# Output norm with its sums of squares on 16 rows, and a recurrence normaliser from one square

**Trace summary.** One profiled execution on the slowest core, in us unless ns is written; L12 is line 12 of the kernel. 1 busy time (PEld: TensorE's weight loads), 2 busy tenths in 40 slices (PEclk: granted clock), 3 DMA queues, 4 the chain that ended last, 5 costly groups with the idle time before them and its releaser, 6 DMA issues.

```text
span 1993.0 us, 28789 instructions
## 1 busy us (share of the span) xinstructions
PE 1772.9 (89%) x12004; PEld 1486.2 (75%) x12004; DVE 947.4 (48%) x1669; ACT 610.6 (31%) x834; POOL 187.4 (9%) x336
## 2 busy tenths in 40 slices
PE   4899988999767788999989998989986687899998
PEld 3799987776434466999979998967754354699998
DVE  2443342484676434433453332436756654344442
ACT  2433331043221323333343332211423133244331
POOL 0000003500034000000000000062003220000000
PEclk8899999898777889999989999999987688999999
DMA  9465465422011562655535565463200127425452
GB/s 315 147 200 190 143 190 161 131 89 66 6 46 33 176 191 86 212 190 169 170 127 190 191 199 171 133 185 101 95 24 25 39 81 231 137 85 170 133 161 71
DMA packets 260314, 272.06 MB, mean 137 GB/s; under 512 B 10860, under 2 KB 255058, under 8 KB 260184
## 3 DMA queue, kind: packets, MB, share of 16 engines
q1 hardware_dynamic: 247308, 250.50, 39.4%
q0 software_dynamic: 12000, 19.63, 3.8%
q10 hardware_dynamic: 876, 0.09, 0.0%
HBM read 264.68 MB, written 5.50 MB: 136 GB/s over the span
## 4 chain that ended last, share of the span: by engine, by line
PE 78%; DVE 15%; ACT 3%; DMA 2%; issue 1%; SPq 1%; DVEq 0%; ACTq 0%
PE bank L801 16%; PE bank L803 15%; PE bank L802 15%; PE bank L902 9%; PE bank L1308 4%; PE bank L1027 3%; PE bank L730 2%; PE bank L1209 1%; DVE sq L2236 1%; PE bank L761 1%; DMA ring<-in_w_ada_dram 1%; DVE big L1873 1%; PE bank L748 1%; DVE big L1953 1%; DMA ring<-in_w_ffn_out_dram 1%
## 5 line engine op out<-in xcount | busy, mean ns | idle before, releaser
L803 PE MATMUL bank<-hT_r,ring_r 128*128 128x320 f32 x1408 | 437.5, 311 | 0.0
L803 PEld LDWEIGHTS bank<-hT_r,ring_r 128*128 128x128 f32 x1408 | 267.6, 190 | 0.0
L801 PE MATMUL bank<-hT_r,lat_pages_r 128*128 128x320 f32 x704 | 220.7, 314 | 14.3 <-DVE gates_r L1645 14.1
L1628 DVE TENSOR_TENSOR ring_r<-ring,lat_pages_r 128x2048 fp32r<-128x2048 f32 (+1 forms) x68 | 151.3, 2229 | 170.3 <-ACT lat_pages_r L1339 170.3
L803 PE MATMUL bank<-big_r,ring_r 128*128 128x320 f32 x704 | 219.3, 311 | 0.0
L802 PE MATMUL bank<-gates_r,lat_pages_r 128*128 128x320 f32 x704 | 218.8, 311 | 0.0
L902 PE MATMUL bank<-hT,ring 128*128 128x320 f32 x736 | 210.8, 446 | 8.3 <-DVE hT L1641 8.3
L902 PEld LDWEIGHTS bank<-hT,ring 128*128 128x128 f32 x736 | 143.6, 197 | 68.1 <-issue 13.4
L1339 ACT ACTIVATE lat_pages_r<-ring 128x2048 fp32r<-128x2048 f32 (+1 forms) x68 | 126.5, 1862 | 149.0 <-DMA ring<-in_w_ffn_out_dram 62.0
L801 PEld LDWEIGHTS bank<-hT_r,lat_pages_r 128*128 128x128 f32 x704 | 133.6, 190 | 22.8 <-issue 20.0
L801 PE MATMUL bank<-hT_r,conv_r 128*128 128x320 f32 x352 | 112.2, 319 | 24.3 <-DVE ring_r L1628 16.0
(11 more groups left out here) (511 smaller groups left out, 3164.0 us busy)
## 6 DMA issues: line engine op xcount, KB each, us to landing
ring<-in_w_ffn_in_dram SPq DMA_DIRECT2D x88, 1024.0 KB, 5.7
ring<-in_w_ada_dram SPq DMA_DIRECT2D x40, 1024.0 KB, 6.2
sqk<-in_w_ada_dram SPq DMA_DIRECT2D x32, 1024.0 KB, 7.4
ring<-in_w_ffn_out_dram SPq DMA_DIRECT2D x32, 1024.0 KB, 6.0
ring<-in_w_in_dram SPq DMA_DIRECT2D x20, 1024.0 KB, 5.6
ring<-in_w_ffn_out_dram SPq DMA_DIRECT2D x16, 768.0 KB, 6.4
lat_pages<-in_cache_mla_latent_dram POOLq DMA_DIRECT2D x128, 64.0 KB, 2.1
ring<-in_w_out_dram SPq DMA_DIRECT2D x8, 1024.0 KB, 11.0
```

What stands on the lines that cost most here:

```text
L801: mm(out, w_h, x_h, start=start, stop=False)
L803: return mm(out, w_l, x_h, start=False, stop=stop)
L1628: go(v.tensor_tensor(slot_r(n, nk, 256), slot(n, nk, 256), w_hi_r[(w * FT + i) % HI][:, 0:nk].bitcast(F32), ALU.subtract), w_low)
```

**Timings so far.**

| what | value |
|---|---|
| time, median of 3 runs | 1995.06 us (1989.88 to 1995.41) |
| the profiled execution | 1994.64 us |
| its span | 1993.0 us |
| mean granted clock of TensorE, as a share of full speed | 0.92 |
| PE busy | 1772.9 us (89%) |
| DVE busy | 947.4 us (48%) |
| ACT busy | 610.6 us (31%) |
| chain that ended last, by engine | PE 78%, DVE 15%, ACT 3%, DMA 2% |
| stretch 652 to 725 us (output norm, layer 0): PE, DVE, ACT busy | 57.96, 33.90, 26.45 of 73.00 us, clock 0.85 |
| stretch 1625 to 1698 us (output norm, layer 1): PE, DVE, ACT busy | 56.90, 33.83, 26.63 of 73.00 us, clock 0.87 |
| stretch 1512 to 1526 us (RG-LRU normaliser, layer 1): PE, DVE, ACT busy | 4.55, 8.80, 7.89 of 14.00 us, clock 0.72 |
| ACT table loads at the roots of the model-wide norms (L1357) | 4 of 1.283 us each |

**Computes.**

```python
# RG-LRU: the factor in front of the input
log_a = -LRU_C * r * jax.nn.softplus(-lam)
a = jnp.exp(log_a)
bterm = jnp.sqrt(-jnp.expm1(2.0 * log_a)) * (i * xb)

# after the four groups: 16 heads of 64 channels
y = jnp.concatenate([y_a, y_b, y_c, y_d], axis=-1).reshape(b, L, N_OUT_HEADS, HEAD_DIM)
y = rms_norm(y, w['out_norm'].reshape(N_OUT_HEADS, HEAD_DIM)).reshape(b, L, D_MIX)
x = x + g2 * (y @ w['w_out'])
```

**Patch.**

1. Output norm: TensorE sums chunk after chunk into one bank, chunk k giving rows 2k and 2k + 1, until 16 rows hold the mean squares of the 16 heads (the selector carries the 1/64). ScalarE takes one root with the epsilon as bias, VectorE one reciprocal of 16 x 320, and TensorE spreads each head's row over 64 partitions with a broadcast column of the identity (two products a chunk, `out_spread`). VectorE scales a chunk straight from the bank. The 64 sample columns of chunks 6 and 7, which come last, go through a small copy of the same steps on 4 rows (`out_last`).
2. RG-LRU: the normaliser is formed as (1 + a * a) * tanh(z), which needs no reciprocal.
3. ScalarE is told to load the square root's table ahead of the squares of each model-wide norm.

```diff
@@ -179,7 +179,9 @@
-        headsel = sb("headsel", 48)
+        selectors = sb("selectors", 64)
+        headsel, headsum = selectors[:, 0:48], selectors[:, 34:64]
@@ -279,6 +281,8 @@
         invs = carve(big, M0, 5, T)
+        root3 = sqx[:, 0]
+        root4 = carve(sq, T, NB * TS)
         mtok = carve(sq, 0, 2, T)
@@ -448,14 +452,14 @@
...
-"on_pe": 5, "on_root": 5, "on_inv": 5, "on_scaled": 5
+"on_pe": 12, "on_root": 2, "on_inv": 2, "on_scaled": 10
...
@@ -1243,16 +1247,41 @@
-            def out_norm(n):
-                pe.wait_ge(*due(on_sq, n + 1))
-                if n:
-                    pe.wait_ge(*due(on_inv, n))
-                k0, c0, c1 = BATCH[n]
-                for k in range(k0, k0 + 2):
-                    ins = mm(bank[2 + k % 2][:, c0:c1], c("ones64"), sqx[:, k, c0:c1], start=True, stop=True)
+            def out_sums():
+                for n in range(4):
+                    pe.wait_ge(*due(on_sq, n + 1))
+                    k0, c0, c1 = BATCH[n]
+                    for k in range(k0, k0 + 2):
+                        ins = mm(bank[2][0:16, c0:c1], headsum[:, 14 - 2 * k:30 - 2 * k], sqx[:, k, c0:c1],
+                                 start=k == 0, stop=k == 7)
                 ins.then_inc(on_pe, 1)
+            def out_spread(k):
+                pe.wait_ge(*due(on_inv, 1))
+                if k >= 2:
+                    pe.wait_ge(*due(on_scaled, k - 1))
+                c1 = T if k < 6 else TP
+                for r in range(2):
+                    ins = mm(bank[2 + k % 2][64 * r:64 * r + 64, 0:c1], c("ident", 16)[:, 2 * k + r:2 * k + r + 1].to_broadcast([16, 64]),
+                             root3[0:16, 0:c1], start=True, stop=True)
+                ins.then_inc(on_pe, 1)
+            def out_last():
+                pe.wait_ge(*due(on_sq, 5))
+                pe.wait_ge(*due(on_scaled, 8))
+                for k in (6, 7):
+                    ins = mm(bank[2][0:4, 0:NB * TS], headsum[:, 26 - 2 * k:30 - 2 * k], sqx[:, k, TP:T], start=k == 6, stop=k == 7)
+                ins.then_inc(on_pe, 1)
+                pe.wait_ge(*due(on_inv, 2))
+                for k in (6, 7):
+                    for r in range(2):
+                        row = 2 * (k - 6) + r
+                        ins = mm(bank[3 if k == 6 else 2][64 * r:64 * r + 64, P:P + NB * TS],
+                                 c("ident", 4)[:, row:row + 1].to_broadcast([4, 64]), root4[0:4], start=True, stop=True)
+                    ins.then_inc(on_pe, 1)
@@ -1263,25 +1292,30 @@
             soft_spread(2)
-            out_norm(0)
+            out_sums()
             ada_pair(10)
...
             value(2)
-            out_norm(1)
+            out_spread(0)
+            out_spread(1)
             value_taken(2)
...
             ada_pair(12)
-            out_norm(2)
+            out_spread(2)
+            out_spread(3)
             turn(7)
...
             score(7)
-            out_norm(3)
+            out_spread(4)
+            out_spread(5)
             ada_pair(14)
+            out_spread(6)
             soft_turn(3)
...
             soft_spread(3)
+            out_spread(7)
             ada_pair(16)
@@ -1293,10 +1327,10 @@
             ins.then_inc(mla_pe, 1)
-            out_norm(4)
+            out_last()
             ada_turn(l, 17, ada_rows_mix[:, 1], 1, 2 * ADA_FFN)
-            pe.wait_ge(*due(on_scaled, 5))
+            pe.wait_ge(*due(on_scaled, 10))
             for m in range(KD):
@@ -1397,6 +1431,8 @@
                             high(0, i, l + 1)
+                    if mp == 3:
+                        ac.preload_act_table_set("sqrt_and_others")
                     if w == 0 or l + 1 < depth:
@@ -1536,7 +1573,7 @@
             ac.wait_ge(*due(lru_dve, 1))
-            o.go(f(lm, lm, ACT.Sqrt, scale=2.0), lru_act)
+            o.go(f(lm, lm, ACT.Sqrt), lru_act)
             att_copy(2)
@@ -1562,8 +1599,11 @@
             def on_sqrt(n):
-                ac.wait_ge(*due(on_inv, n + 1))
-                o.go(f(batch(sqx, n), batch(sqx, n), ACT.Sqrt), on_root)
+                ac.wait_ge(*due(on_pe, 1 if n == 0 else 10))
+                if n == 0:
+                    o.go(f(root3[0:16], bank[2][0:16, 0:T], ACT.Sqrt, bias=eps[0:16]), on_root)
+                else:
+                    o.go(f(root4[0:4], bank[2][0:4, 0:NB * TS], ACT.Sqrt, bias=eps[0:4]), on_root)
@@ -1575,13 +1615,11 @@
             att_copy(6)
-            on_sqrt(1)
             ada_copy_mix(11)
...
             att_copy(7)
-            on_sqrt(2)
             ada_copy_mix(13)
@@ -1590,10 +1628,10 @@
             soft_copy(3)
-            on_sqrt(3)
             ada_copy_mix(17)
             on_square(4)
-            on_sqrt(4)
+            on_sqrt(1)
+            ac.preload_act_table_set("sqrt_and_others")
             for k in range(KD):
@@ -1760,8 +1798,9 @@
                 go(v.memset(eps, EPS))
-                do(v.memset(headsel[:, :], 0.0))
+                do(v.memset(selectors[:, :], 0.0))
                 go(v.tensor_copy(headsel[:, 16:32].rearrange("p (h n) -> p h n", h=2), bview(c("rows64"), 8)))
+                go(v.tensor_scalar(headsum[:, 14:16], c("rows64"), 1.0 / 64, None, MUL))
                 go(v.memset(csT[:, KD * NQ:P], 0.0), c_taken)
@@ -2099,9 +2138,8 @@
             ve.wait_ge(*due(lru_act, 2))
-            do(v.tensor_scalar(lm, lt, 1.0, None, ADD))
-            do(v.reciprocal(lm, lm))
-            do(v.tensor_tensor(lm, lm, lt, MUL), lru_dve)
+            do(v.tensor_tensor(lm, la, la, MUL))
+            do(v.scalar_tensor_tensor(lm, lm, 1.0, lt, ADD, MUL), lru_dve)
             do(v.tensor_tensor(lb_, li, cv[:, 6:8], MUL))
@@ -2228,44 +2266,45 @@
             def invert(n):
-                k0, c0, c1 = BATCH[n]
-                ve.wait_ge(*due(on_pe, n + 1))
-                for k in range(k0, k0 + 2):
-                    go(v.tensor_scalar(sqx[:, k, c0:c1], bank[2 + k % 2][:, c0:c1], 1.0 / 64, EPS, MUL, ADD))
-                o.settle()
-                go(v.reciprocal(sqx[:, k0:k0 + 2, c0:c1], sqx[:, k0:k0 + 2, c0:c1]), on_inv)
-            def scale(n):
-                k0, c0, c1 = BATCH[n]
                 ve.wait_ge(*due(on_root, n + 1))
-                for k in range(k0, k0 + 2):
-                    x = hT[:, k, c0:c1]
-                    go(v.scalar_tensor_tensor(x, x, col("out_norm", k), sqx[:, k, c0:c1], MUL, MUL),
-                       on_scaled if k > k0 else None)
+                x = root3[0:16] if n == 0 else root4[0:4]
+                go(v.reciprocal(x, x), on_inv)
+            def scale(k):
+                ve.wait_ge(*due(on_pe, k + 2))
+                x = hT[:, k, 0:T if k < 6 else TP]
+                go(v.scalar_tensor_tensor(x, x, col("out_norm", k), bank[2 + k % 2][:, 0:T if k < 6 else TP], MUL, MUL), on_scaled)
+            def scale_last(k):
+                ve.wait_ge(*due(on_pe, k + 5))
+                x = hT[:, k, TP:T]
+                go(v.scalar_tensor_tensor(x, x, col("out_norm", k), bank[3 if k == 6 else 2][:, P:P + NB * TS], MUL, MUL), on_scaled)
...
             invert(0)
+            scale(0)
+            scale(1)
             soft_values(2)
-            scale(0)
-            invert(1)
             att_inv(6)
             att_scores(6)
-            scale(1)
-            invert(2)
+            scale(2)
+            scale(3)
             att_inv(7)
-            scale(2)
+            scale(4)
+            scale(5)
             att_scores(7)
             soft_max(3)
+            scale(6)
             soft_row(3)
             soft_less(3)
-            invert(3)
+            scale(7)
             soft_values(3)
-            scale(3)
             ve.wait_ge(*due(mla_pe, 12))
             do(v.tensor_copy(hT[:, 6:8, TP:T], bank[7][:, 0:128].rearrange("p (j n) -> p j n", j=2)), mixed)
-            invert(4)
-            scale(4)
+            invert(1)
+            scale_last(6)
+            scale_last(7)
             ada_mod(l, 40, 72, 1, NADA)
...
             half_gate(2)
```

More of the change, by code:

```diff
@@ L450, in trunk @@
                "ssd_pe": 7, "att_t": 8, "att_k": 32, "soft_pe": 16, "lru_pe": 2, "group_used": 4, "hg_pe": 9,
-               "hg_bc": 8, "on_pe": 5, "wo_done": KD, "squared": 24, "root_ready": 3, "ssd_act": 6, "h_prompt": 24,
+               "hg_bc": 8, "on_pe": 12, "wo_done": KD, "squared": 24, "root_ready": 3, "ssd_act": 6, "h_prompt": 24,
                "h_high": 8, "w_high": 2 * FT, "silu_done": 2 * KF, "act_high": 2 * KF, "mla_act": 2, "mla_root": 2,
                "win_act": 10, "silu_conv": 1, "prob_act": 8, "att_tc": 8, "att_sq": 32, "att_rk": 8, "soft_act": 8,
-               "lru_act": 3, "on_sq": 5, "on_root": 5, "ssd_act_in": 3, "xn_ready": 12, "h_sample": 12,
+               "lru_act": 3, "on_sq": 5, "on_root": 2, "ssd_act_in": 3, "xn_ready": 12, "h_sample": 12,
                "h_lowered": 8, "w_low": 2 * FT, "gu_used": 2 * KF, "act_lowered": 2 * KF, "fo_used": 2 * KD,
@@ L457, in trunk @@
```

(2 more changed lines are left out.)

**Predicted.** The prediction took TensorE as busy for 89% of the span but idle in both changed places. Its terms, 8 + 5 + 1.5 = 14.5 us saved, gave 1980.5 us, range 1971 to 1990.

**Effect.** Run time went down by 1.1%.

| | before | after |
|---|---|---|
| time, median | 1995.06 us (9 runs, 1987.68 to 2002.97) | 1970.83 us (9 runs, 1967.26 to 1982.69) |
| ratio after / before | | 0.9894, 95% interval 0.9869 to 0.9919 |
| the profiled execution, its span | 1994.64, 1993.0 us | 1967.89, 1966.2 us |
| PE, DVE, ACT busy | 1772.9, 947.4, 610.6 us | 1773.0, 904.7, 611.5 us |

The kernel became faster by 1.1%: the ratio times 1995.06 us is 1973.9 us, 21 us less. VectorE lost 43 us of work in the whole run, and TensorE's total is unchanged.

What follows compares the result with a forecast made beforehand.

Steps and rivals of the forecast that it cites:

- the term of the output norm: Output norm: 9.7 us of waits removed against 6 to 8 us more TensorE work; 2.5 us a layer, 5 us.
- The normaliser's reciprocal stands in the chain: RG-LRU stretch: the 4.16 us reciprocal goes, two passes of 0.83 us replace three; 4 us a layer, 8 us.
- ScalarE stood at a root behind the long reciprocals: Output norm, before the score products: ScalarE's root waited for 4.17 us reciprocals; nearly all of 7.9 us goes.
- 6 to 8 us more TensorE work a layer: Output norm: block of sums grows 3.5 to 5 us; sixteen spreading products take 4 to 9 us for 3.5.
- About 1 us less VectorE work near the end: Output norm, near its end: about 1 us less VectorE work, counted as gain beside the 9.7 us of waits.
- The early table loads: Three or four norms: loading the table early hides part of 1.283 us at each; 1 to 2 us.
- DMA is near its limit where the last tiles are read: Reads of the last conditioning tiles: DMA is near its limit, but the tiles' order stays; nothing subtracted.
- The strongest way to the other side: Output norm: serial spreading at lowered clock and longer first block cost 8 us a layer more; 1996 us; slower given 0.04.

**Why the prediction was right, and where it was short.**

The prediction was 1980.5 us, range 1971 to 1990, from three terms: 8 us for the RG-LRU normaliser, 5 us for the output norm and 1.5 us for early table loads. The median of the runs is 1970.83 us, 0.2 us below the lower end; the ratio of the compared runs, 0.9894 (0.9869 to 0.9919), gives 1973.9 us, inside the range and 6.6 us below the predicted time. Direction and mechanism were right, and the term of the output norm was too small. Below, the stage of the output norm means the stretch from its first sum of squares to the first product with `w_out`, once in each of the two layers.

The main cause of the gain is that VectorE's reciprocals of 128 x 640, 4.16 us each, no longer stand between other engines' steps. With a multiplication of 0.50 us in their place in the old norm, and nothing else changed, the kernel took 24.7 us less. Put in alone, the new norm took 10.2 us off (ratio 0.9949, 0.9926 to 0.9971) and the new RG-LRU normaliser 7.8 us (0.9961, 0.9945 to 0.9977). The table loads alone gave 3 us (0.9985, 0.9972 to 0.9997). These sum to 21.0 us, and the whole change measured 21.1 us; with intervals of 3 to 5 us either way on the larger two, so close a match is partly chance. The runs of the kernel before fall into two groups some 5 us apart, and so do those of the kernel after, some 10 us apart, for a reason that was not found; each ratio rests in part on how many of either were drawn.

- *The normaliser's reciprocal stands in the chain, and the attention's next step waits for the root: 4 us a layer.* Right. From VectorE's first pass to ScalarE's root the time fell from 5.57 to 1.71 us in both layers, and with the new normaliser put in alone ScalarE's copies for the next sequence came 3.87 us sooner in both layers. By the start of the output norm 5.1 us were gained in one layer and 3.5 us in the other.
- *ScalarE stood at a root behind the long reciprocals, which held the score products for 7.9 us; this goes.* Right. The wait left the list in the trace after. With the reciprocals alone replaced by a multiplication of 0.50 us, the stage fell from 72.7 to 58.4 us in layer 0 and from 72.6 to 60.8 us in layer 1; 8.8 and 10.0 us of it were idle time of TensorE, and the rest was the same products at a higher mean clock.
- *6 to 8 us more TensorE work a layer stand against that, which leaves 2.5 us a layer, 5 us.* This is the step that was mis-sized. The prediction's own figures, 9.7 us of waits and 1 us of VectorE work against 6 to 8 us of TensorE work, leave 2.7 to 4.7 us, and 2.5 us lies below them. The new norm alone took 10.2 us off, and the stage is 4.8 and 5.5 us shorter with the whole change. TensorE's work in the stage grew by 3.4 us in layer 0 (from 57.66 to 61.04 us) and by 4.2 us in layer 1 (from 56.58 to 60.82 us), while its idle time fell by 8.2 and 9.6 us. The block of sums grew as predicted, from 2.45 to 6.71 us, 4.3 us. The spreading was counted at 0.5 to 1.1 us a chunk and took 0.61 us, so eight chunks are about 4.9 us for the 3.5 us of the blocks they replace, 1.4 us more. Those make 5.7 us, just under the 6 to 8 us counted, and the rest of TensorE's work in the stage took 2.3 us less in layer 0, at a mean granted clock of 0.88 against 0.85, and 1.5 us less in layer 1, at 0.88 in both kernels; that part was not in the prediction at all. A chunk's two products of 64 columns go to the two halves of the partitions and run side by side: at the 0.54 us that a product of 320 columns takes with `w_out` (eight in 4.31 us), one after the other would need 1.08 us a chunk. The Trainium skill has this in "TensorE: Matmul & The Clock Gate", "Part 3: Packing small matmuls — row/col tiling": products with a small output width run at the same time where each writes another group of columns. The trace agrees, with 1.22 us for four such products.
- *About 1 us less VectorE work near the end.* This did not shorten the end; the last part of the stage grew. From the copy of the sample columns to `hT` to the product with `w_out` it was 4.2 us in layer 0 (720.73 to 724.90 us) and is 5.45 us (705.17 to 710.62 us); in layer 1 it was 3.6 us and is 5.44 us. A table load of 1.28 us and the last turning products of 1.81 us are now in that chain. Moving the turning products into TensorE's wait of 1.9 us shortened the stage by 1.0 and 0.7 us.
- *The early table loads are worth 1 to 2 us.* Not shown. Alone they measured 3 us with an interval of 0.6 to 5.6 us, but their ten runs took 1987.4 to 1991.8 us, and the shorter ten of the twenty runs of the kernel before took 1987.7 to 1990.2 us. At layer 0's second norm the trace shows 0.4 us saved, since the last sum of squares covers the rest of the load.
- *DMA is near its limit where the last tiles are read, and nothing is subtracted.* Right. TensorE's wait for a conditioning tile was 0.5 us in one layer's stage before and is 0.6 us in one layer's stage after. The chain of waits runs over such a read in both kernels, 7.69 us before and 7.78 us after.
- *The strongest way to the other side, the spreading one after another at the lower clock, 1996 us.* It did not come. The sums ran at a granted clock of 0.50 for 5 of their 6.7 us, but the spreading of the eight chunks ran at 1.00, 0.61 us a chunk.

What stays open is how much of the TensorE work in this stage costs time. Short reciprocals in the old norm were worth 24.7 us, 14.5 us more than the new norm. The longer sums and the spreading (5.7 us a layer) and the longer end (1.3 and 1.8 us) add up to 14.5 us, but that is only a sum: it leaves out that with the short reciprocals the mean clock of the stage was 0.94 and 0.89, and 0.88 in both layers with the whole change. When four of the eight sums were taken away, 2.7 us a layer, the stage did not become shorter but longer by 1.3 and 5.5 us, since TensorE then ran at 1.2 GHz for 11 to 17 us later in it. What makes the clock fall there was not settled. That the missing sums did it is not shown either, as four of the nine runs of the whole change took as long as that kernel. The clock also moves single executions: 4.4 us of the 26.8 us between the two profiled spans lie ahead of both changed places, where the kernel before had such a stretch.

**What to carry to other kernels.**

A long elementwise pass on an idle engine costs its full time where in-order engines on both sides stop at it: look at which of the waits of the busiest engine lead back to it through a third engine. Do per-head work on one row a head and spread the result, if the spreading products are narrow enough to run side by side; count what they add by the records of similar narrow products and not of full ones. Then look at the end of the stage, where work that used to fill a wait may have become part of the chain.

**What the runs showed of the hardware.**

- The clock of a stretch can outweigh the work in it. In the profile of a kernel with four products of 320 columns fewer, the granted clock of a stretch some 40 us later was 0.51 and not 0.99 (2.4 GHz is 1.0), and the stage took 72.6 us and not 67.1 us. TensorE had been busy for 33.55 of the 36 us ahead of it in one and for 32.93 of 35 us in the other.
- VectorE's reciprocal of 128 x 640 took 4.17 us and a multiplication of the same elements by a constant 0.50 us. The new reciprocal of 16 x 320 took 2.14 us, 6.7 ns a column as against 6.5 ns on 128 rows, so rows left out save nothing; the gain is that eight chunks of columns became one.
- A table load of ScalarE took 1.28 us, and the root followed within 0.02 us (1667.61 to 1668.91 us), with the square ahead of the load ending at 1667.60 us. The Trainium skill, "ScalarE: Activation LUTs", "What ACT_TABLE_LOAD costs", gives about 1283 ns for the load, which the trace shows, and a drain of about 1380 ns on top of it for every switch, which it does not: here the switch costs the load alone.
